# Weight-rounding work re-placed on ScalarE and GpSimd, and a row broadcast done by a plain matmul, in a two-block transformer kernel

## The chip, the cores and the metric

The kernel runs on one core of a Trainium2 chip. The metric is the device time of one execution in microseconds (us), as the median of several runs. TensorE does the matrix products, VectorE and ScalarE the elementwise work, GpSimd (POOL in the rows) part of the preparation of the weights, and SyncE issues the weight loads.

## The reference

The input is 512 tokens of width 1024 and 256 memory tokens, all in float32. The first block applies this layer twice; the second applies its own layer twice.

```python
def _layer(x, mem, ...):                      # first block, DEPTH = 2
    proj = x @ w_in
    ...                                       # four attention branches A, B, C, M
    gated = concat([ya*silu(ag), yb*silu(bg), yc*silu(cg), ym*silu(mg)])
    return _layer_norm(alpha * x + gated @ w_out, ln_gain, ln_bias)

def second_block(x, ...):                     # DEPTH = 2
    for l in range(DEPTH):
        p = rmsnorm(x, norm1[l]) @ w_in[l]
        y_f = fourier_mix(u, w_fourier[l], b_fourier[l])
        y_a = windowed_gqa(q, k, v, sink[l])
        mix = concat([rmsnorm(y_f, ...), rmsnorm(y_a, ...)])
        x = x + mix @ w_o[l]
        h = rmsnorm(x, norm2[l])
        up = dwconv_centred(h @ w_up[l], conv_w[l], conv_b[l])
        gate, val = up[..., :D_FF], up[..., D_FF:]
        x = x + (silu(gate) * val) @ w_down[l]
```

Branch M attends to the memory tokens: its keys and values are `mem @ w_mem_kv[l]`, 512 columns wide, which arrive in two weight chunks of 256 columns.

## The kernel before

**Split products.** Activations lie transposed in SBUF (features on partitions, 512 tokens along the free axis). Each float32 operand of a large product is split into a rounded part and a remainder (`xh`, `xl` and `w_hi`, `w_lo`), and `r3` (its matmuls are at L495) does three matmuls for one product: remainder by rounded, rounded by remainder, rounded by rounded. A projection of one 128-column tile is 8 x 3 = 24 matmuls of 512 columns, and most weight chunks hold two tiles, 48 matmuls.

**The weight stream.** All weights come as one sequence of chunks, in the order of their use. Chunk c lives in slot c % 2 of three buffers of two slots each. Four engines pass it on, each with its queue in program order:

1. SyncE loads it into `w_stage` once the split of chunk c-2 is done (`w_split`).
2. ScalarE rounds it into `w_hi` (`round_chunk`, L974, or `round_weights`, L1308, of the same form). It waits for the load and for TensorE's first matmul of chunk c-1 (`w_used`), which shows that slot c % 2 is free.
3. GpSimd writes `w_lo = w_stage - w_hi` (L481), in 1 or in 8 pieces, and signals `w_split`.
4. TensorE waits for `w_split` in `begin_chunk`.

`segments()` says for each stretch of chunks who rounds (`by_act` True: ScalarE; False: GpSimd, L471, multiplying by a row of ones) and in how many pieces GpSimd works (`PIECES` = 8). Before the change GpSimd rounds only the first two chunks of the second block.

Where ScalarE's calls stand in its program is written out by hand between its other work. The places that matter here:

- At the end of layer 0 of the first block it rounds the last output-projection chunks (`b1_chunk(0, 14..16)`), then the two memory chunks of layer 1 (chunks 19 and 20: `mem_chunk(1, 0)` and `mem_chunk(1, 1)`), then does its part of the layer norm.
- TensorE at that place does the output projection (chunks 15 to 18), `memory(1,0,0)`, the mean, the broadcast of the mean, `memory(1,0,1)`, `memory(1,1,0)` (the first use of chunk 20), the variance, the broadcast of the inverse deviation, `memory(1,1,1)`, and then the projections of layer 1. `memory` is 24 matmuls of 256 columns.
- At the start of each feed-forward part of the second block (chunks `b2_chunk(l, 13)` on, one pair of gate and value tiles each; here the first is called F0, the next F1, F2) TensorE does gate and value of F0, the sum of squares, gate of F1, the broadcast of the norm, value of F1, and then F2 in a loop. ScalarE rounds F1, takes the square root (`norm_std`), rounds F2 = `b2_chunk(l, 15)`, and only then starts `glu(0, 0)`: the middle convolution tap of gate and value of F0 (L1318, after VectorE has normed them, L1806), SiLU (L1323), rounding of the product (L1325).
- In the loop over the rest, `glu` of tile f rounds the chunk of tile f+2 behind its two taps.
- In the last down projection of a layer (8 chunks, one output tile each) `prepare_norm(k)` squares and rounds tile k of the new activations on ScalarE (L1293, L1294), once VectorE has added it (L1788). The first two chunks of the next layer are rounded in the same loop, the first of them before `prepare_norm(6)`.

**Broadcasts.** `spread` (L620) turns four columns of per-token values into a row repeated on all 128 partitions: per 128 tokens one TensorE transpose of the column, broadcast to 128 x 128. It is called 16 times: in each layer of the first block twice for the latent norms and once each for mean and deviation, and in each layer of the second block for two norms of the residual (`inv_bc`) and two of the mix (`yf_bc`, `ya_bc`). `mean` (L611) sums over partitions with matmuls of one column: four matmuls per tile. `rotate` (L637) is one plain float32 matmul of 512 columns.

Of the kernel before, what the change touches and what calls it, by code (L numbers as in the profile page):

```python
# [51 lines left out]
def b1_chunk(l, k):  # L52
    return 2 * k if l == 0 and k < 2 else l * B1_CHUNKS + 2 + k
# [6 lines left out]
def segments():  # L60

    marks = [(0, True, 1), (b1_chunk(0, AHEAD // 2), True, PIECES), (b1_chunk(1, 0), True, 1),
             (b1_chunk(1, AHEAD // 2), True, PIECES), (b2_chunk(0, 0), False, PIECES), (b2_chunk(0, 2), True, PIECES), (b2_chunk(0, 13), None, 0)]
    segs = [(c, end - c, SLOT, "mixed", c, by_act, pieces) for (c, by_act, pieces), (end, _, _) in zip(marks, marks[1:])]
    for l in range(DEPTH):
        if l:
            row = b2_chunk(0, 13) + 13 * (l - 1)
            segs.append((b2_chunk(l, 0), 2, SLOT, "mixed", row, True, 1))
            segs.append((b2_chunk(l, 2), 11, SLOT, "mixed", row + 2, True, PIECES))
        c = b2_chunk(l, 13)  # L70
        for n, (f0, nf) in enumerate(HALVES):
            early = 2 if n == 0 else 0
            if early:
                segs.append((c, early, UP_WIDTH, "up", l * FT, True, PIECES))
            segs.append((c + early, nf - early, UP_WIDTH, "up", l * FT + f0 + early, True, 1))
            segs.append((c + nf, KD, nf * P, f"down{n}", l * KD, True, 1))
            c += nf + KD
    return segs
# [155 lines left out]
def build(nc, dram, out):  # L234
# [3 lines left out]
    with ctx:  # L238
# [248 lines left out]
        def _(pe):  # L487
# [128 lines left out]
            def spread(name, r, col):  # L616

                o = acquire(name)
                for t in range(TT):
                    ins = nc.tensor.transpose(o[:, t * P:t * P + P], r[:, col + t:col + t + 1].to_broadcast([P, P]), ident[:, :])  # L620
# [332 lines left out]
        def _(act):  # L953
# [89 lines left out]
            for l in range(DEPTH):  # L1043
# [133 lines left out]
                if ahead:  # L1177
                    for half in range(2):
                        round_chunk(mem_chunk(l + 1, half))
# [29 lines left out]
            for l in range(DEPTH):  # L1209
# [92 lines left out]
                round_chunk(b2_chunk(l, 15), UP_WIDTH)  # L1302
# [8 lines left out]
                for h, (f0, nf) in enumerate(HALVES):  # L1311
                    def glu(i, first, width):
                        for s in range(2):
# [6 lines left out]
                            if first > 0 or s > 0 or h > 0:  # L1320
                                round_weights(i, c0 + first + s + 2, width)
# [20 lines left out]
                for k in range(KD):  # L1342
                    if k + 2 < KD:
                        round_weights(0, c0 + 2 + k, nf * P)
                    if l + 1 < DEPTH:
                        if k + 2 == KD:
                            round_chunk(b2_chunk(l + 1, 0))
                        prepare_norm(lambda k: ("down", l, 1, k), "g1", l + 1, k)
                        if k + 1 == KD:
                            round_chunk(b2_chunk(l + 1, 1))  # L1350
# [638 lines left out]
```

## Time and profile before

| | before |
|---|---|
| median of 3 runs | 1822.33 us (1821.32 to 1823.3) |
| profiled execution, time | 1822.33 us |
| profiled execution, span | 1820.4 us |
| TensorE matmul busy | 1737.6 us, 95% of the span |
| VectorE / ScalarE / GpSimd busy | 43% / 39% / 37% |
| mean granted TensorE clock | 0.97 |

The span is the stretch that the profiler shows; the execution's own time is 1.9 us more. TensorE's records overlap, so its pace is read from starts, not from durations. The granted clock is 1.00 at 2.4 GHz and 0.50 at 1.2 GHz.

### The profile page before, as it was taken

Reading aid. Unit: us, or ns where it says so; the run is one execution under the profiler, and the core shown is the slowest. Engines: PE = TensorE matmul, PEld = TensorE weight load, DVE = VectorE, ACT = ScalarE, POOL = GpSimd, SP = SyncE. Lnnn points to the kernel's source line nnn. Section 1 sums busy time; section 2 is a strip of 40 time slices with the busy share of each in tenths; the row PEclk is TensorE's granted clock in tenths of the full one; section 3 lists DMA queues with packets and bytes.
Section 4 is the critical chain, followed back from the end, with each engine's and each line's share of the span. In section 5 each row is a group of like instructions: output and inputs, shape, how many; then the busy total and the mean of one; then the engine's idle time right before and its main releaser. Section 6 shows DMA issues by size and latency. Waiting matters only on the chain.

```text
span 1820.4 us, 24531 instructions
## 1 busy us (share of the span) xinstructions
PE 1737.6 (95%) x9020; PEld 1366.9 (75%) x9020; DVE 775.2 (43%) x1470; ACT 704.8 (39%) x1138; POOL 678.1 (37%) x523
## 2 busy tenths in 40 slices
PE   6999999999899979989999999999997999999999
PEld 5775568787566767867888888878885888888887
DVE  7226464402646264454455114432455354402541
ACT  4434452524445152554443223333355344312431
POOL 3432215442311642324444344344231544344433
PEclk9999999999999979999999999999998999999999
DMA  6211103222110211122222222222111222223222
GB/s 257 94 71 34 61 24 116 93 93 71 47 47 24 83 46 61 57 71 70 93 93 81 90 106 94 88 96 99 65 53 42 93 93 92 90 95 107 100 68 93
DMA packets 24896, 148.02 MB, mean 81 GB/s; under 512 B 3185, under 2 KB 3569, under 8 KB 10737
## 3 DMA queue, kind: packets, MB, share of 16 engines
q1 hardware_dynamic: 22128, 140.13, 22.0%
q10 hardware_dynamic: 2688, 6.82, 1.0%
q8 instruction: 52, 0.85, 0.2%
q14 instruction: 28, 0.22, 0.0%
HBM read 144.84 MB, written 2.10 MB: 81 GB/s over the span
## 4 chain that ended last, share of the span: by engine, by line
PE 66%; issue 20%; POOL 7%; DVE 3%; ACT 2%; DMA 1%; POOLq 0%; ACTq 0%; DVEq 0%
PE ring L495 57%; POOL w_lo L481 7%; PE scores L543 2%; PE ring L567 2%; PE outs L557 2%; PE ring L581 1%; PE ring L637 1%; DMA xt<-in_x 1%; PE ring L874 1%; ACT probs L1019 1%; DVE g L1670 1%; PE ring L611 1%; DVE mix_l L1675 0%; ACT w_hi L974 0%; ACT xh L1201 0%
## 5 line engine op out<-in xcount | busy, mean ns | idle before, releaser
L481 POOL TENSOR_TENSOR w_lo<-w_stage,w_hi 128x258 fp32r<-128x258 f32 (+5 forms) x503 | 666.7, 1355 | 1106.3 <-ACT w_hi L974 705.4
L495 PE MATMUL ring<-xh,w_lo 128*128 128x512 f32 x1296 | 520.1, 401 | 23.5 <-DVE w_lo L1377 10.7
L495 PE MATMUL ring<-xh,w_hi 128*128 128x512 f32 x1296 | 514.1, 397 | 0.0
L495 PE MATMUL ring<-xl,w_hi 128*128 128x512 f32 x1296 | 513.5, 396 | 0.0
L495 PEld LDWEIGHTS ring<-xh,w_lo 128*128 128x128 f32 x1296 | 245.7, 190 | 87.0 <-DVE w_lo L1377 10.7
L495 PEld LDWEIGHTS ring<-xh,w_hi 128*128 128x128 f32 x1296 | 245.7, 190 | 56.1
L495 PEld LDWEIGHTS ring<-xl,w_hi 128*128 128x128 f32 x1296 | 246.3, 190 | 53.3
L1308 ACT ACTIVATE w_hi<-w_stage 128x2048 fp32r<-128x2048 f32 (+2 forms) x70 | 116.6, 1666 | 158.7 <-PE ring L495 158.7
L974 ACT ACTIVATE w_hi<-w_stage 128x2064 fp32r<-128x2064 f32 (+2 forms) x81 | 130.7, 1623 | 111.1 <-PE ring L495 110.5
L1318 ACT ACTIVATE g<-ring,convw 128x512 f32<-128x512 f32 x88 | 68.1, 778 | 245.6 <-DVE ring L1806 245.6
L1019 ACT ACTIVATE probs<-scores,neg_max 128x256 f32<-128x256 f32 (+2 forms) x192 | 96.0, 502 | 130.8 <-DVE neg_max L1463 27.0
L495 PE MATMUL ring<-act_l,w_hi 128*128 128x512 f32 x352 | 139.6, 397 | 0.0
L495 PE MATMUL ring<-act_h,w_lo 128*128 128x512 f32 x352 | 139.1, 395 | 0.0
L1788 DVE TENSOR_TENSOR xt<-xt,ring 128x512 f32<-128x512 f32 x48 | 33.0, 687 | 248.3 <-PE ring L495 248.3
L495 PE MATMUL ring<-act_h,w_hi 128*128 128x512 f32 x352 | 138.7, 394 | 0.0
L1806 DVE TENSOR_TENSOR ring<-ring,tmp 128x512 f32<-128x512 f32 x88 | 61.2, 699 | 172.2 <-PE ring L495 161.9
L1444 DVE COPY probs_t<-ring 128x256 f32<-128x256 f32 (+2 forms) x192 | 79.8, 456 | 36.0 <-PE ring L567 34.9
L495 PEld LDWEIGHTS ring<-act_h,w_lo 128*128 128x128 f32 x352 | 66.0, 188 | 17.1 <-DVE act_l L1819 0.7
L495 PEld LDWEIGHTS ring<-act_h,w_hi 128*128 128x128 f32 x352 | 66.0, 188 | 16.0
L495 PEld LDWEIGHTS ring<-act_l,w_hi 128*128 128x128 f32 x352 | 66.0, 188 | 15.7
L1463 DVE CUSTOM_DVE_ANT_0 scores<-scores,bias_r 128x128 f32<-128x128 f32 (+3 forms) x32 | 15.1, 514 | 136.1 <-PE scores L543 136.1
L567 PE MATMUL ring<-ident,probs 128*128 128x128 f32 x440 | 71.2, 291 | 0.0
(266 smaller groups left out, 2291.4 us busy)
## 6 DMA issues: line engine op xcount, KB each, us to landing
w_stage<-in_mixed SPq DMA_DIRECT2D x64, 1032.0 KB, 4.8
w_stage<-in_up SPq DMA_DIRECT2D x44, 1024.0 KB, 4.9
w_stage<-in_down SPq DMA_DIRECT2D x16, 768.0 KB, 4.2
w_stage<-in_down SPq DMA_DIRECT2D x16, 640.0 KB, 3.8
xt<-in_x ACTq DMA_DIRECT2D x4, 512.0 KB, 11.5
out_t<-xt ACTq DMA_DIRECT2D x8, 256.0 KB, 2.0
mem_f<-in_mem SPq DMA_DIRECT2D x1, 1024.0 KB, 9.7
bias_r<-in_relb SPq DMA_DIRECT2D x1, 1024.0 KB, 11.5
```

The lines of the kernel that those rows point to most:

```text
L481: ins = nc.gpsimd.tensor_tensor(w_lo[:, slot, cols], w_stage[:, slot, cols], w_hi[:, slot, cols].bitcast(F32), ALU.subtract)
L495: ins = nc.tensor.matmul(o, lhs, rhs, start=start, stop=stop, skip_group_check=True)
L543: nc.tensor.matmul(s_bank[it["par"]][:, 0:it["nb"] * P], q_of(it), k_of(it, l), start=True, stop=True, skip_group_check=True).then_inc(S(" ...
L557: ins = nc.tensor.matmul(o_bank[it["o"] % 2][lo:lo + 64, it["qt"] * P:it["qt"] * P + P], v_of(it, l, j), probs_t[:, it["par"], j * P:j * P ...
L567: ins = nc.tensor.transpose(o[:, j * P:j * P + P], probs[:, it["n"] % 3, j * P:j * P + P], ident[:, :])
L974: ins = A(w_hi[:, c % 2, first:last], w_stage[:, c % 2, first:last], ACT.Copy)
L1019: A(probs[:, n % 3, 0:w], s_bank[it["par"]][:, 0:w], ACT.Exp, bias=per_row(neg_max, it), scale=1.0 if it["branch"] == "M" else -1.0, accum ...
L1308: A(w_hi[:, c % 2, 0:width], w_stage[:, c % 2, 0:width], ACT.Copy).then_inc(S("w_hi_done"), 1)
L1318: A(g[:, 4 * s + 2 + v, :], bank((kind, l, f0 + first + s))[:, :], ACT.Identity, bias=convw[:, l, taps, 4 * v + 3:4 * v + 4], scale=convw[ ...
L1444: v.tensor_copy(probs_t[:, it["par"], 0:w], bank(("T", n))[:, 0:w]).then_inc(freed(("T", n)), 1)
L1788: v.tensor_tensor(xt[:, k, :], xt[:, k, :], bank(name)[:, :], ALU.add).then_inc(freed(name), 1)
L1806: v.tensor_tensor(bank(name)[:, :], bank(name)[:, :], tmp[:, 0, :], ALU.mult).then_inc(S("normed"), 1)
```

## The change

The change has four parts: the two memory chunks of layer 1 are rounded by GpSimd and no longer by ScalarE; the first two chunks of layer 1 of the second block are split in 8 pieces, and the first of them is rounded after `prepare_norm(6)`; F2 is rounded inside `glu(0, 0)` and no longer ahead of it; `spread` uses a plain float32 matmul against the identity for each transpose.

```diff
 def segments():
-    marks = [(0, True, 1), (b1_chunk(0, AHEAD // 2), True, PIECES), (b1_chunk(1, 0), True, 1),
+    marks = [(0, True, 1), (b1_chunk(0, AHEAD // 2), True, PIECES), (mem_chunk(1, 0), False, PIECES), (b1_chunk(1, 0), True, 1),
...
         if l:
             row = b2_chunk(0, 13) + 13 * (l - 1)
-            segs.append((b2_chunk(l, 0), 2, SLOT, "mixed", row, True, 1))
-            segs.append((b2_chunk(l, 2), 11, SLOT, "mixed", row + 2, True, PIECES))
+            segs.append((b2_chunk(l, 0), 13, SLOT, "mixed", row, True, PIECES))
...
                 for t in range(TT):
-                    ins = nc.tensor.transpose(o[:, t * P:t * P + P], r[:, col + t:col + t + 1].to_broadcast([P, P]), ident[:, :])
+                    ins = nc.tensor.matmul(o[:, t * P:t * P + P], r[:, col + t:col + t + 1].to_broadcast([P, P]), ident[:, :],
+                                           start=True, stop=True, skip_group_check=True)
...
                 if ahead:
-                    for half in range(2):
-                        round_chunk(mem_chunk(l + 1, half))
                     take_memory(l + 1, 0, 0)
...
                 round_chunk(b2_chunk(l, 14), UP_WIDTH)
                 norm_std(("ms", 2 * l + 1))
-                round_chunk(b2_chunk(l, 15), UP_WIDTH)
...
-                            if first > 0 or s > 0 or h > 0:
-                                round_weights(i, c0 + first + s + 2, width)
+                            round_weights(i, c0 + first + s + 2, width)
...
                     if l + 1 < DEPTH:
-                        if k + 2 == KD:
-                            round_chunk(b2_chunk(l + 1, 0))
                         prepare_norm(lambda k: ("down", l, 1, k), "g1", l + 1, k)
-                        if k + 1 == KD:
-                            round_chunk(b2_chunk(l + 1, 1))
+                        if k + 2 >= KD:
+                            round_chunk(b2_chunk(l + 1, k + 2 - KD))
```

## Rows read from the trace of the kernel before

**Rows 1.** The page, busy time of each engine and TensorE's granted clock in 40 slices.

```profile
PE 1737.6 (95%) x9020; PEld 1366.9 (75%) x9020; DVE 775.2 (43%) x1470; ACT 704.8 (39%) x1138; POOL 678.1 (37%) x523
...
PEclk9999999999999979999999999999998999999999
```

**Rows 2.** The chain that ended last, 880 to 1260 us: start, duration, what.

```profile
889.39 343.89 PE ring L495 x1483
...
1235.37 4.68 POOL w_lo L481
```

**Rows 3.** Timelines of ScalarE, GpSimd, TensorE, feed-forward start: start, us, idle before.

```profile
883.70 1.92 ACT L974 ACTIVATE w_hi<-w_stage 128x2048 fp32r<-128x2048 f32 x1
890.88 1.45 ACT L1318 ACTIVATE g<-ring,convw 128x512 f32<-128x512 f32 x2 [5.27 <-DVE ring L1806]
892.35 1.28 ACT L1323 ACT_TABLE_LOAD   x1
...
885.70 4.61 POOL L481 TENSOR_TENSOR w_lo<-w_stage,w_hi 128x2048 fp32r<-128x2048 f32 x1 [4.72 <-ACT w_hi L974]
...
894.80 0.39 PE L495 MATMUL ring<-xh,w_lo 128*128 128x512 f32 x1
```

**Rows 4.** Timelines of VectorE, ScalarE, GpSimd, TensorE, end of layer 0's down projection.

```profile
1233.07 0.69 DVE L1788 TENSOR_TENSOR xt<-xt,ring 128x512 f32<-128x512 f32 x1 [5.05 <-PE ring L495]
...
1233.36 1.94 ACT L974 ACTIVATE w_hi<-w_stage 128x2064 fp32r<-128x2064 f32 x1 [4.59 <-PE ring L495]
...
1240.78 0.63 ACT L1293 ACTIVATE g<-xt 128x512 f32<-128x512 f32 x1 [4.36 <-DVE xt L1788]
...
1241.93 1.92 ACT L974 ACTIVATE w_hi<-w_stage 128x2064 fp32r<-128x2064 f32 x1
...
1255.33 5.65 POOL L481 TENSOR_TENSOR w_lo<-w_stage,w_hi 128x258 fp32r<-128x258 f32 x8 [6.73 <-ACT w_hi L974]
...
1240.10 0.50 PE L495 MATMUL ring<-xh,w_lo 128*128 128x512 f32 x1
```

**Rows 5.** Timelines of ScalarE, GpSimd, TensorE, first block, end of both layers.

```profile
311.19 1.93 ACT L974 ACTIVATE w_hi<-w_stage 128x2064 fp32r<-128x2064 f32 x1 [9.07 <-PE ring L495]
...
337.73 0.26 ACT L1041 ACTIVATE stat<-ring,vec 128x4 f32<-128x4 f32 x1
...
313.19 6.10 POOL L481 TENSOR_TENSOR w_lo<-w_stage,w_hi 128x258 fp32r<-128x258 f32 x8 [4.43 <-ACT w_hi L974]
...
624.32 5.09 POOL L471 TENSOR_TENSOR w_hi<-w_stage,one_row 128x258 fp32r<-128x258 f32 x8 [3.10 <-PE ring L495]
...
321.84 0.28 PE L495 MATMUL ring<-mem_h,w_lo 128*128 128x256 f32 x1
...
329.91 0.39 PE L495 MATMUL ring<-w_hi,mem_l 128*128 128x256 f32 x1 [0.41 <-POOL w_lo L481]
...
332.83 3.63 PE L611 MATMUL ring<-ones,g 128*128 128x1 f32 x32
```

**Rows 6.** Timeline of TensorE, two broadcasts, a mean and a rotation.

```profile
888.79 0.60 PE L620 MATMUL scores<-ident,rtok 128*128 128x128 f32 x4
...
650.44 1.12 PE L620 MATMUL ring<-ident,rtok 128*128 128x128 f32 x4 [0.57 <-DVE rtok L1634]
...
324.65 0.95 PE L611 MATMUL ring<-ones,g 128*128 128x1 f32 x8
...
713.15 1.02 PE L637 MATMUL ring<-k,rot 128*128 128x512 f32 x2
```

**Rows 7.** Windows: us, busy of PE, PEld, DVE, ACT, POOL, clock, DMA; last, sum of four.

```profile
152.40:155.80 3.40, 1.38 (x4) 0.44 (x3) 3.33 (x6) 0.00 (x0) 0.00 (x0) 1.00 0.00 0
155.80:159.20 3.40, 3.40 (x12) 1.80 (x12) 2.68 (x6) 0.00 (x0) 0.00 (x0) 0.50 0.00 0
...
637.10:661.00 23.90, 16.42 (x58) 12.71 (x58) 16.89 (x27) 14.85 (x23) 5.30 (x7) 0.50 0.11 42
...
sum 44.30, PE 30.66 PEld 24.48 DVE 34.62 ACT 27.05 POOL 9.38; mean PE 7.66 PEld 6.12 DVE 8.65 ACT 6.76 POOL 2.35
```

## The prediction

> **What bounds the kernel now.** I read the page first. TensorE is busy for 95% of the span and no other engine passes 43%; its clock is full almost everywhere [rows 1]. Next comes the chain that ended last. In the feed-forward parts it is one run of TensorE matmuls, 343.89 us without a break [rows 2], broken only where GpSimd's `w_lo` of the second block's layer 1 comes just before TensorE's next chunk. So the kernel is bound by TensorE's queue, and what counts is each place where TensorE would wait for a weight chunk. A wait added in such a stretch is not given back. Then I read the timelines around the edited places [rows 3 to 5], the form of the broadcasts [rows 6], and windows for the clock [rows 7]. The sum is made against the profiled execution, 1822.33 us, which is also the median of the runs.
>
> **F2 rounded inside `glu(0, 0)`, two layers.** Before, ScalarE rounds F2 at 883.70, GpSimd splits it from 885.70 for 4.61 us and is done at 890.31, and TensorE takes it at 894.80: a slack of 4.5 us. After, the rounding stands behind the two taps of F0, and these wait for the norm, which comes from the broadcast behind gate of F1. The taps start at 890.88, and the next work of ScalarE can start 1.35 us later (its next instruction, a table load, stands at 892.35) [rows 3]. So: 892.2, plus 1.9 us of rounding, plus 0.1 us of hand-over (as from 885.62 to 885.70), plus 4.6 us of split, makes 898.9 against 894.8. TensorE waits 4.1 us. A slower broadcast moves both sides alike. Layer 1 has the same order and the same durations (this pattern stands twice in the trace, once in the rows). Two layers: 8.2 us. ScalarE gains nothing from it: the 1.92 us leave a gap in which it waits 5.27 us for VectorE [rows 3]. What is queued behind the moved rounding is the SiLU of F0 and with it VectorE's norm of F1, late by 1.9 us; these set the rounding of F3, but TensorE needs F3 only 11 us after F2, which is now late too, so nothing more is exposed. The load of F4 waits for F2's split, about 9 us later than before, and is still needed two chunks later; it is hidden. Bounds for the wait: 3.5 us if the rounding can start under the tail of the taps, 4.6 us if the split slows by a tenth, as splits in pieces do (5.65 and 6.10 us) [rows 4, 5].
>
> **First chunk of layer 1, second block.** TensorE ends the down projection at about 1239.87 (its last start in the timeline, 1239.64, plus its pace of 0.23) and starts the chunk at 1240.10, so it already waits about 0.2 us: the slack is used up. After, `prepare_norm(6)` goes ahead. VectorE's add ends at 1233.76; the two ScalarE instructions take 1.15 us from the first start to the next instruction's (1240.78 to 1241.93, for the next tile) [rows 4]. The rounding starts at 1234.94, not 1233.36: 1.6 us late. The split in 8 pieces takes 5.65 us where one piece takes 4.68 [rows 2, 4]: 1.0 us more. Sum: 2.55 us. It is on TensorE's path whole. The second chunk is ready by 1251 and needed at 1254.5: its pieces cost nothing. Bounds 1.6 to 3.5 us, from pieces that cost nothing to pieces of 6.10 us plus the slip.
>
> **Memory chunks on GpSimd.** ScalarE gives up two roundings of 1.93 us, at 311.19 and about 11 us later, both ahead of waits on TensorE and VectorE: no gain on the path. The same form of work stands at the end of the other layer: rounding 5.09 us, split 6.10 us, together with the hand-over of 0.1 us 11.3 us. Chunk 19 can start when the old rounding did, 311.2, and is ready at 322.5; TensorE wants it at 321.84 (the first start of `memory(1,0,0)`) [rows 5]: a wait of 0.7 us. Chunk 20 needs its slot, freed by TensorE's first matmul on chunk 19, so GpSimd starts at 322.8 and is ready near 334.0. TensorE was there at 329.5 and waited 0.41 us; with the first wait and the slower broadcast ahead of it, it is there near 330.6 and waits 3.4 us. Behind it stand `memory(1,1,0)`, 2.9 us, and the variance, 3.63 us, to 340.6. ScalarE took the square root at 337.73 [rows 5]; now it takes it at about 340.7. This is 3.0 us on the layer norm, which everything in layer 1 waits for. It includes the broadcast of the mean. The cover that could hide some is VectorE's centring chain, which ends about 1.5 us ahead of that variance. Bounds: 1.5 us (GpSimd's two steps at 10.0 us) and 5 us (at 12.5 us, with VectorE's sums slowed).
>
> **Broadcasts.** A spread takes 0.60 us for four transposes, the last record alone 0.27: starts are 0.11 us apart. In the code a mean of one tile is four plain matmuls and leaves 8 records; a rotation is one and leaves 2. So a plain float32 matmul is two records, and a rotation's are 0.43 us apart for 512 columns, 0.107 for 128. Their weight loads lie under them, as the 8 records of a mean, which are all loads, take 0.95 us, 0.11 each. A spread becomes 8 x 0.11 = 0.88 us and not 0.44: 0.44 us more, or 0.88 at the half clock (650.44: 1.12 us) [rows 6]. Of 16 spreads, the four in attention sit before a VectorE chain that holds up TensorE by 2.0 us a little later: 1.0 us for the four. One mean is in the sum above. One mean and two deviations at the half clock: 2.7. Four norms of the residual in dense TensorE work: 1.8. Of the two pairs of the mix only the first of each delays: 0.9. Sum 6.4 us. Bounds 2.5 us (only the norms and mix) and 13 us (weight loads not hidden, so each record costs 0.22).
>
> Here a rule of the Trainium skill speaks too. TensorE: Matmul & The Clock Gate, section Terms, says that the transpose mode of TensorE is 4 times faster for float32. By it a spread would be 1.76 us where the transposes take 0.44, 1.3 us more each and some 17 us in the sum; these rows differ with it, since a plain matmul of 128 columns comes out at 0.21 us and a transpose at 0.11, so I do not use it.
>
> **The clock.** Between 152.4 and 155.8 TensorE was busy 1.38 of 3.4 us, and the next 3.4 us were granted 0.50 [rows 7]. Waits of 4.1 us in a full-clock stretch should bring the same: 3.4 us at half clock lose 1.7 us. I charge it fully for the two feed-forward waits (3.4), and by about two thirds or three quarters for the shorter ones (1.1 at 1240, 1.3 at 334). Bounds: nothing, or twice as much.
>
> **Sum.** 8.2 + 2.55 + 3.0 + 6.4 + 5.8 = 26 us: 1822.3 + 26 = **1848.3 us**, 1.4% slower.
>
> **The rivals.**
>
> - *Waits without the clock, broadcasts half hidden* (chance 0.12). The waits are 13.7 us by program order, but the clock stays full and the spreads cost 2.5: 16 us, 1838.5. For it: the wait of 2.7 us at 1240 is short, and TensorE's work around it is dense.
> - *Everything at its upper bound* in the broadcasts (0.10): weight loads of the new form are not hidden beside 128 columns. Four records more become 13 us in place of 6.4, and with some clock more it is 1857 to 1860. Against it: the 0.11 us of the mean's records.
> - *The clock gives it back*, the other sign (0.04). TensorE runs at half clock for 23.9 us around the last layer norm; with three shorter such stretches (at 336.7, 821.4 and 1398.2) that have spreads in or just before them, it is 44.3 us [rows 7]. If the plain matmuls held the clock up there, at most 22 us would come back, and if the new waits then cost no clock either (5.8 us), the result is 1848.3 - 27.8 = 1820.5. It decides from about 44 us of half clock removed. Against it: the rows in the long stretch are waits for VectorE, which no matmul of 0.9 us fills. The rule behind it is that of TensorE: Matmul & The Clock Gate, Part 4, that transposes do not count as TensorE being busy; this case's trace before can't show it, as it has no plain broadcast.
> - *No change* (0.03): F2's move is hidden. It would need the norm to reach the taps before 886.8 (890.88 less 4.1), while the broadcast that feeds it starts at 888.79 [rows 3, 6]. I see no way there but keep the rest of the chance for errors in my reading.
>
> The likeliest case has 0.71. A measurement of this kernel can tell about 0.2% (3.6 us) from no change. Slower 0.94, same 0.03, faster 0.03. The range: down to 1836 it takes in the case without clock loss, with the memory part at its lower bound too; up to 1859 the case of unhidden weight loads.
>
> **What would show it.** In the trace after: TensorE idle ahead of F2 for 4.1 us in both layers, ended by GpSimd's `w_lo`; the first chunk of layer 1 of the second block with an idle of about 2.8 us before it; `memory(1,1,0)` starting after an idle of 3.4 us that `w_lo` ends, after GpSimd's rounding in 8 records of 0.6 us; spreads in 8 records over 1.0 us; and a half-clock stretch behind each feed-forward wait. The prediction is wrong if the clock holds after these waits (then near 1842), if GpSimd's 16 pieces for a chunk run well under 11 us there, or if TensorE finds a later wait that swallows some of it, most of all in attention, where VectorE and ScalarE also set the pace.

## The result, and the profile after

| | before | after |
|---|---|---|
| median of 4 runs each | 1822.82 us (1821.32 to 1825.53) | 1851.49 us (1846.31 to 1853.43) |
| ratio after to before | | 1.0151, interval 1.0126 to 1.0176 |
| profiled execution, time / span | 1822.33 / 1820.4 us | 1850.35 / 1848.4 us |
| mean granted clock, profiled execution | 0.970 | 0.968 |

Of all executions in this document one, in the first experiment below, took 5465.65 us, some three times the others, and is left out of its median and its ratio.

The changed kernel is 1.5% slower, 28.7 us by the medians and 28.0 by the two profiled executions. The forecast was 1848.3, range 1836 to 1859. The changed kernel's lines have moved a little: `r3` is now L494, `w_lo` L480, the GpSimd rounding L470, `spread` L619.

The page after, the rows that answer to [rows 1]:

```profile
PE 1750.2 (95%) x9084; PEld 1379.2 (75%) x9084; DVE 776.8 (42%) x1470; ACT 701.2 (38%) x1136; POOL 692.2 (37%) x553
...
PEclk9999989899998979999999999999999999999999
```

The 64 new PE instructions are the broadcasts (16 x 4 records more). TensorE's busy time grew by 12.6 us only and the span by 28.0: more than half of the loss is time in which TensorE does nothing. Nothing in these averages says where; that takes the timelines.

The start of the feed-forward part of layer 0, after, which answers to [rows 3] (ScalarE, GpSimd, TensorE; start, us, idle before):

```profile
898.70 1.45 ACT L1315 ACTIVATE g<-ring,convw 128x512 f32<-128x512 f32 x2 [7.77 <-DVE ring L1800]
900.04 1.91 ACT L1305 ACTIVATE w_hi<-w_stage 128x2048 fp32r<-128x2048 f32 x1
901.96 1.28 ACT L1319 ACT_TABLE_LOAD   x1
...
902.02 4.52 POOL L480 TENSOR_TENSOR w_lo<-w_stage,w_hi 128x2048 fp32r<-128x2048 f32 x1 [13.68 <-ACT w_hi L1305]
...
902.38 0.40 PE L494 MATMUL ring<-xh,w_hi 128*128 128x512 f32 x1
906.68 0.79 PE L494 MATMUL ring<-xh,w_lo 128*128 128x512 f32 x1 [3.90 <-POOL w_lo L480]
```

Read it downwards: the taps end, the rounding of F2 starts at 900.04 and not, as before, 11 us ahead of TensorE's need; the split follows at 902.02; TensorE has issued the last matmul of F1 at 902.38 (free at 902.61 by its pace of 0.23) and takes F2 at 906.68. The wait is 4.07 us. The table load is now behind the rounding. The first matmul takes 0.79 where it took 0.39 [rows 3]: the clock is half by then. Windows over the last 3.4 us ahead of that, the half-clock stretch, the same stretch at the first chunk of layer 1, and the memory product (us; PE busy and instructions; granted clock; DMA share; GB/s):

```profile
902.30:905.70 3.40, 0.47 (x3) 1.00 0.00 0
905.70:912.50 6.80, 5.82 (x14) 0.50 0.46 154
1257.30:1264.10 6.80, 5.88 (x14) 0.50 0.44 158
332.20:339.10 6.90, 5.42 (x26) 0.51 0.45 154
```

TensorE is busy for 5.82 us at half clock behind the F2 wait, work that would take 2.9 us at full clock by the ratio of the clocks. The starts agree: the 48th matmul of F2 starts 13.57 us behind the first, and 10.76 us before the change.

The end of layer 0's down projection, after (answers to [rows 2, 4]); VectorE, ScalarE, GpSimd, TensorE:

```profile
1247.79 0.69 DVE L1782 TENSOR_TENSOR xt<-xt,ring 128x512 f32<-128x512 f32 x1 [5.05 <-PE ring L494]
...
1249.67 1.91 ACT L974 ACTIVATE w_hi<-w_stage 128x2064 fp32r<-128x2064 f32 x1
...
1251.66 6.51 POOL L480 TENSOR_TENSOR w_lo<-w_stage,w_hi 128x258 fp32r<-128x258 f32 x8 [6.10 <-ACT w_hi L974]
...
1254.36 0.39 PE L494 MATMUL ring<-act_h,w_hi 128*128 128x512 f32 x1
1258.22 0.79 PE L494 MATMUL ring<-xh,w_lo 128*128 128x512 f32 x1 [3.47 <-POOL w_lo L480]
```

The rounding comes 1.88 us behind the start of VectorE's add (before: 0.29), the split takes 6.51 us and not 4.67, and TensorE waits 3.63 us (1254.59 to 1258.22) where it waited 0.2.

The memory chunks, after (answers to [rows 5]); GpSimd, TensorE, ScalarE:

```profile
310.18 5.10 POOL L470 TENSOR_TENSOR w_hi<-w_stage,one_row 128x258 fp32r<-128x258 f32 x8 [2.47 <-PE ring L494]
315.36 6.10 POOL L480 TENSOR_TENSOR w_lo<-w_stage,w_hi 128x258 fp32r<-128x258 f32 x8
...
321.52 0.39 PE L494 MATMUL ring<-mem_h,w_lo 128*128 128x256 f32 x1 [0.51 <-POOL w_lo L480]
322.05 4.96 POOL L470 TENSOR_TENSOR w_hi<-w_stage,one_row 128x258 fp32r<-128x258 f32 x8 [0.59 <-PE ring L494]
...
325.80 1.16 PE L619 MATMUL ring<-ident,stat 128*128 128x128 f32 x8 [0.42 <-DVEq L1617]
...
327.09 6.53 POOL L480 TENSOR_TENSOR w_lo<-w_stage,w_hi 128x258 fp32r<-128x258 f32 x8
...
333.68 0.58 PE L494 MATMUL ring<-w_hi,mem_l 128*128 128x256 f32 x1 [3.92 <-POOL w_lo L480]
338.96 3.71 PE L610 MATMUL ring<-ones,g 128*128 128x1 f32 x32
...
342.71 0.27 ACT L1041 ACTIVATE stat<-ring,vec 128x4 f32<-128x4 f32 x1 [1.82 <-PE ring L610]
```

Chunk 19 costs TensorE 0.51 us. Chunk 20 is ready 23.44 us after GpSimd began (310.18 to 333.62) and TensorE waits 4 us. The product behind takes 5.3 us (333.68 to 338.96) where it took 2.9 [rows 5]. From the moment the first rounding starts to the square root are 32.5 us, and 26.5 before (311.19 to 337.73): 6.0 us.

### The profile page after: what moved, and what is told of

Same layout as the page of the kernel before. It is cut to its first block, busy times and chain, and to the rows that moved or that the text cites. A ratio compares the mean times of both kernels' runs of the same rounds, so it can differ in the third digit from the quotient of the medians.

```text
span 1848.4 us, 24688 instructions
## 1 busy us (share of the span) xinstructions
PE 1750.2 (95%) x9084; PEld 1379.2 (75%) x9084; DVE 776.8 (42%) x1470; ACT 701.2 (38%) x1136; POOL 692.2 (37%) x553
## 4 chain that ended last, share of the span: by engine, by line
PE 50%; issue 31%; POOL 11%; DVE 3%; ACT 3%; DMA 1%; POOLq 0%; ACTq 0%; DVEq 0%
PE ring L494 38%; POOL w_lo L480 11%; PE scores L542 3%; PE ring L566 2%; PE outs L556 2%; PE ring L580 1%; PE ring L637 1%; DMA xt<-in_x 1%; ACT probs L1019 1%; PE ring L874 1%; DVE g L1664 1%; PE ring L610 1%; ACT w_hi L974 1%; POOL w_hi L470 1%; DVE mix_l L1669 0%
## 5 line engine op out<-in xcount | busy, mean ns | idle before, releaser
L480 POOL TENSOR_TENSOR w_lo<-w_stage,w_hi 128x258 fp32r<-128x258 f32 (+5 forms) x517 | 670.7, 1330 | 1116.6 <-ACT w_hi L974 691.1
L494 PE MATMUL ring<-xh,w_lo 128*128 128x512 f32 x1296 | 522.3, 403 | 36.0 <-POOL w_lo L480 14.5
L494 PE MATMUL ring<-xh,w_hi 128*128 128x512 f32 x1296 | 515.4, 398 | 0.0
L494 PE MATMUL ring<-xl,w_hi 128*128 128x512 f32 x1296 | 515.1, 397 | 0.0
L494 PEld LDWEIGHTS ring<-xh,w_lo 128*128 128x128 f32 x1296 | 246.9, 191 | 100.3 <-issue 15.5
L494 PEld LDWEIGHTS ring<-xh,w_hi 128*128 128x128 f32 x1296 | 246.7, 190 | 56.5
L494 PEld LDWEIGHTS ring<-xl,w_hi 128*128 128x128 f32 x1296 | 247.3, 191 | 53.6
L1305 ACT ACTIVATE w_hi<-w_stage 128x2048 fp32r<-128x2048 f32 (+2 forms) x72 | 120.5, 1673 | 158.7 <-PE ring L494 158.7
L974 ACT ACTIVATE w_hi<-w_stage 128x2064 fp32r<-128x2064 f32 (+2 forms) x77 | 123.0, 1607 | 88.2 <-PE ring L494 87.9
L494 PE MATMUL ring<-act_l,w_hi 128*128 128x512 f32 x352 | 139.7, 397 | 0.0
L494 PE MATMUL ring<-act_h,w_lo 128*128 128x512 f32 x352 | 139.1, 395 | 0.0
L494 PE MATMUL ring<-act_h,w_hi 128*128 128x512 f32 x352 | 138.5, 394 | 0.0
L1800 DVE TENSOR_TENSOR ring<-ring,tmp 128x512 f32<-128x512 f32 x88 | 61.2, 699 | 183.0 <-PE ring L494 173.1
L494 PEld LDWEIGHTS ring<-act_h,w_lo 128*128 128x128 f32 x352 | 66.0, 188 | 17.2 <-DVE act_l L1813 0.7
L494 PEld LDWEIGHTS ring<-act_h,w_hi 128*128 128x128 f32 x352 | 66.0, 188 | 16.0
L494 PEld LDWEIGHTS ring<-act_l,w_hi 128*128 128x128 f32 x352 | 66.0, 188 | 15.6
```

Source lines behind the costliest of these rows:

```text
L480: ins = nc.gpsimd.tensor_tensor(w_lo[:, slot, cols], w_stage[:, slot, cols], w_hi[:, slot, cols].bitcast(F32), ALU.subtract)
L494: ins = nc.tensor.matmul(o, lhs, rhs, start=start, stop=stop, skip_group_check=True)
L974: ins = A(w_hi[:, c % 2, first:last], w_stage[:, c % 2, first:last], ACT.Copy)
L1305: A(w_hi[:, c % 2, 0:width], w_stage[:, c % 2, 0:width], ACT.Copy).then_inc(S("w_hi_done"), 1)
L1800: v.tensor_tensor(bank(name)[:, :], bank(name)[:, :], tmp[:, 0, :], ALU.mult).then_inc(S("normed"), 1)
```

## The experiments

Twelve kernels ran, in three groups of four. The kernels of a group share their runs of the kernel before, 23 to 27 of them, median 1822.97, 1822.52 and 1824.23 us. For each I give the median, its excess over that median, and the ratio with its interval; 0.001 of the ratio is 1.8 us.

### One part of the change alone (first group)

**F2 alone**, on the kernel before:

```diff
                 norm_std(("ms", 2 * l + 1))
-                round_chunk(b2_chunk(l, 15), UP_WIDTH)
...
-                            if first > 0 or s > 0 or h > 0:
-                                round_weights(i, c0 + first + s + 2, width)
+                            round_weights(i, c0 + first + s + 2, width)
```

> Only the move of F2's rounding into glu(0, 0), two layers; all else as before. Theory of waits: TensorE idles 4.1 us ahead of F2 in each layer, ended by GpSimd's w_lo, and the stretch at half clock behind it costs 2 to 3 us more, as the trace after shows; together 12 to 14 us over before. Rival (the waits cost what program order gives and the clock is a side effect that changes nothing): 8.2 us. Rival (it is hidden): under 2 us.

Measured: 1834.81 us, +11.8 (five executions), ratio 1.0058 (1.0042 to 1.0074). The wait before F2 is [3.91 <-POOL w_lo] in this trace too. The half-clock stretch behind it is 3.4 us long and not 6.8. A window inside it:

```profile
899.40:902.70 3.30, 3.30 (x10) 0.50 0.95 315
```

TensorE is busy in all of it. What follows: this part is the largest, and its clock loss here, 1.65 us, is the 1.7 of the prediction. In the trace each layer costs 5.8 us. In the changed kernel the stretch was twice as long behind a wait of the same length. So the clock's price for one and the same wait is not a constant. Why the stretch was longer there was not tested.

**Both edits at the end of the down projection alone** (eight pieces for the first two chunks, and the first of them behind `prepare_norm(6)`):

```diff
-            segs.append((b2_chunk(l, 0), 2, SLOT, "mixed", row, True, 1))
-            segs.append((b2_chunk(l, 2), 11, SLOT, "mixed", row + 2, True, PIECES))
+            segs.append((b2_chunk(l, 0), 13, SLOT, "mixed", row, True, PIECES))
...
-                        if k + 2 == KD:
-                            round_chunk(b2_chunk(l + 1, 0))
                         prepare_norm(lambda k: ("down", l, 1, k), "g1", l + 1, k)
-                        if k + 1 == KD:
-                            round_chunk(b2_chunk(l + 1, 1))
+                        if k + 2 >= KD:
+                            round_chunk(b2_chunk(l + 1, k + 2 - KD))
```

> Only the first two chunks of layer 1 of the second block: 8 pieces, and the rounding behind prepare_norm(6). Theory of waits: one idle of 3.4 to 3.6 us where there was 0.2, and 2 to 3 us of half clock behind it: 4 to 6 us over before. Rival (my sum on record, pieces at 5.65 us and most of the clock not lost): 2.5 to 3.6 us.

Measured: 1827.97 us, +5.0, ratio 1.0025 (1.0015 to 1.0035).

**Both memory chunks on GpSimd alone:**

```diff
-    marks = [(0, True, 1), (b1_chunk(0, AHEAD // 2), True, PIECES), (b1_chunk(1, 0), True, 1),
+    marks = [(0, True, 1), (b1_chunk(0, AHEAD // 2), True, PIECES), (mem_chunk(1, 0), False, PIECES), (b1_chunk(1, 0), True, 1),
...
-                    for half in range(2):
-                        round_chunk(mem_chunk(l + 1, half))
                     take_memory(l + 1, 0, 0)
```

> Only the two memory chunks of layer 1 rounded by GpSimd. Theory of waits: waits of about 0.7 and 3.5 to 4 us in TensorE, the second with half clock behind it that stretches memory(1,1,0): 4 to 6 us over before. Rival (VectorE's centring chain covers it, as ScalarE and not TensorE set the square root before): under 2 us.

Measured: 1831.05 us, +8.1, ratio 1.0037 (1.0023 to 1.0052). More than forecast; taken up again below.

**The plain matmuls in `spread` alone:**

```diff
-                    ins = nc.tensor.transpose(o[:, t * P:t * P + P], r[:, col + t:col + t + 1].to_broadcast([P, P]), ident[:, :])
+                    ins = nc.tensor.matmul(o[:, t * P:t * P + P], r[:, col + t:col + t + 1].to_broadcast([P, P]), ident[:, :],
+                                           start=True, stop=True, skip_group_check=True)
```

> Only the 16 broadcasts as plain float32 matmuls. My pricing: 8 records 0.11 us apart, 0.44 us more each at full clock, 0.9 at half: 4 to 7 us over before. Rival (the rule that the transpose form is 4 times faster): 1.3 us more each at full clock, about 17 us in all. Rival (plain matmuls hold the clock up where transposes do not): below before, and fewer stretches at 0.50 around the layer norms.

Measured: 1824.27 us, +1.3, ratio 1.0007 (0.9994 to 1.0019). Each broadcast did get longer by what was forecast, and still almost nothing arrives. The granted clock of these executions was 0.969 to 0.975, median 0.974; that of the runs of before in the same group 0.967 to 0.971, median 0.970.

The four excesses add up to 26.2 us by the medians and 23 by the ratios, against 28.7 and 27.5 (23 to 32) for the whole change. The parts explain the whole within its interval.

### The price of the half clock (second and third group)

**The changed kernel with fillers:** 17 matmuls without use, 0.23 us each, in TensorE's queue behind the hidden projection of F1. They stand in the wait for F2 and do not shorten it.

```diff
                         proj(("val", l, 1), (c + 1) % 2, 1)
+                        wait_taken(pe, ("ms", 2 * l + 1))
+                        for n in range(17):
+                            nc.tensor.matmul(banks[4][:, :], wtile(w_hi, (c + 1) % 2, n % KD, 0), xh[:, n % KD, :],
+                                             start=True, stop=True, skip_group_check=True)
```

> The changed kernel with 17 matmuls of 512 columns and no use for their result, put into the queue of TensorE between the hidden projection of F1 and that of F2, in both layers; nothing else differs. In the changed kernel TensorE waits 4.07 us there for the low part of F2 and then runs at half clock for 6.8 us. Theory: the stall costs its own length and, on top, what the half clock takes, some 2.8 us in each layer, because TensorE has nothing to do while it waits. The fillers (17 times 0.23 us = 3.9 us) stand in the wait, so the wait costs the same, no half-clock stretch follows, and the time is about 5.6 us under the changed kernel's 1851.5: 1845 to 1848. Rival one: the granted clock is given by something other than the idle time, the half-clock stretch stays or moves elsewhere, and the time is that of the changed kernel, 1851, or up to 2 us above it where the fillers outlast the wait. Rival two: the stretch moves only by some microseconds and half is gained: 1849.

Measured: 1846.94 us (1843.36 to 1848.04), 4.5 under the changed kernel; ratio to before 1.0126 (1.0110 to 1.0142). The fillers in the timeline of TensorE, layer 0, and the first matmul of F2 behind them:

```profile
902.71 4.11 PE L933 MATMUL scores<-xh,w_hi 128*128 128x512 f32 x17
906.88 0.49 PE L494 MATMUL ring<-xh,w_lo 128*128 128x512 f32 x1
```

and the windows of the fillers and of what follows them:

```profile
902.70:906.80 4.10, 4.10 (x18) 1.00 0.00 0
906.80:913.60 6.80, 6.74 (x30) 1.00 0.44 154
```

F2 starts 0.2 us later than without them (906.88, 906.68), but the next 6.8 us are granted 1.00 and not 0.50 and hold 30 matmuls and not 14. The gain shows in VectorE's norm of F2's value tile, here first without fillers (L1800) and then with them (L1804):

```profile
920.67 0.70 DVE L1800 TENSOR_TENSOR ring<-ring,tmp 128x512 f32<-128x512 f32 x1 [4.79 <-PE ring L494]
```

```profile
918.19 0.70 DVE L1804 TENSOR_TENSOR ring<-ring,tmp 128x512 f32<-128x512 f32 x1 [4.46 <-PE ring L494]
```

Counted from the norm ahead of the taps (897.96 and 898.06), it came 2.6 us earlier in layer 0, and 2.5 in layer 1. The data came no earlier; only TensorE's standing still was taken away, and with it the half clock went. By the medians this is 4.5 of the 5.6 us expected. In the two profiled executions only 2.4 of the 5.0 us arrive: what layer 0 gained was lost again between 1380 and 1420 us, where the kernel with fillers was granted 0.68 for the first 10 us and the changed kernel 1.00. The two intervals of the ratios overlap too, so I made the test again:

**F2 alone, with the same fillers:**

> The kernel before with the move of F2's rounding alone (that run was 1835.2 us) and, as in the run with fillers on the changed kernel, 17 matmuls of 512 columns without use in TensorE's queue between F1 and F2, in both layers. Theory: of the 6.2 us that the move costs in each layer, 4.1 are the wait and 2.0 the half clock behind it; the fillers take the half-clock stretches away and leave the wait: 1835.2 less 4, so 1830.5 to 1832. Rival: the 4.5 us that the fillers gave in the changed kernel were the luck of where other half-clock stretches fell; then 1834 to 1836.

Measured: 1833.06 us (1829.19 to 1836.83), +8.8, ratio 1.0048 (1.0032 to 1.0064), against +11.8 and 1.0058 without them. In its trace the stretch behind F2 is at full clock, and each layer costs 4.3 us, counted between the same two norms, where F2 alone had 5.8. The median alone lies between the two expectations and the ratios' intervals overlap; it is the traces that show it: 4.3 is the wait with the end of the fillers, 1.5 the clock, and in the changed kernel the fillers won back 2.6 and 2.5.

**Fillers in a layer norm of the kernel before**, where TensorE is at half clock: 14 behind the broadcast of the mean in layer 1, 4 in each of the three places between the sums of the variance, 3 before the wait for the inverse. That is 29, as the code calls `hold(4)` three times, and not the 21 that the expectation names.

```diff
                 spread(("mean_bc", l), stat, 0)
+                if not ahead:
+                    hold(14)
...
+                    if k > 0 and not ahead:
+                        hold(4)
...
+                if not ahead:
+                    hold(3)
                 pe.wait_ge(S("ln_inv"), l + 1)
```

> The kernel before with 21 matmuls of 512 columns and no use for their result, put into TensorE's queue in the last layer norm of layer 1: 14 behind the broadcast of the mean, 4 between the pairs of sums of the variance, 3 ahead of the wait for the inverse of the deviation. There TensorE is mostly idle and its granted clock is half: the 32 products of the variance take 7.08 us where at full clock the same 32 take 3.63. Theory: the half clock follows the idle time, matmuls in it hold the full clock, and the sums and what follows gain 2 to 4 us: 1819 to 1821 against 1822.8. Rival one: VectorE sets the pace of that norm and the clock costs nothing there: 1822.8. Rival two: the fillers stand in front of the sums that are wanted and delay them by a microsecond or more: 1824.

Measured: 1824.56 us, +2.0, ratio 1.0004 (0.9994 to 1.0015). The clock was full from 644.7 to 655.0, but the last sum came later than without fillers: VectorE's reciprocal stood 1.25 us further behind. The sums of the variance, before:

```profile
642.80 7.08 PE L611 MATMUL ring<-ones,g 128*128 128x1 f32 x32 [3.27 <-DVE g L1605]
```

and the last of them with fillers:

```profile
649.97 1.17 PE L626 MATMUL scores<-xh 128*128 128x512 f32 x4
650.98 0.95 PE L611 MATMUL ring<-ones,g 128*128 128x1 f32 x8
```

The sums of one tile fell from some 1.8 us to 0.95, and the square root was waiting for TensorE, so the clock was wanted. But four fillers put 1.0 us ahead of the next sums, so that a tile took as long as before, and the 14 held the first sums up by 1.9 us (from the broadcast of the mean to them 6.26 us, before 4.38). The second rival of the expectation is right: these fillers stood in front of wanted work. Whether fewer of them would gain something was not tested. This was the one attempt at a kernel faster than both; none of the twelve is by more than the noise.

### The down projection: two small edits, more than their sum

**Eight pieces alone** (the first diff hunk of the part above):

> The kernel before with one part of the change at the end of layer 0's down projection: the first two rounded chunks of layer 1's second block have their low part subtracted in eight pieces instead of one; their order, and everything else, stays. Theory: eight pieces take about 6.5 us where one takes 4.6, so the first low part comes 1 to 1.9 us later, and the wait of TensorE that was there anyway grows by that: 1824 to 1826 against 1822.8. The rest of the 5.0 us of the whole part of the change (1828.0) is the order: the rounding of the first chunk stands behind the preparation of the layer norm. Rival: the pieces are the larger part, because the longer wait is also what brings the half clock: 1826.5 to 1828. A second rival: TensorE starts on the first pieces as they come and the pieces cost nothing: 1822.8.

Measured: 1825.31 us, +2.8, ratio 1.0009 (0.9999 to 1.0018).

**The order alone** (the second hunk):

> The kernel before with the other half of the change at the end of layer 0's down projection alone: the rounding of layer 1's first chunk stands behind the preparation of tile 6 for the layer norm; the split stays in one piece. Both halves were 1828.0 us, 5.0 over before, the pieces alone 1825.3, 2.8 over. Theory: the rounding is 1.6 us late, the wait grows by 1.6, and a small part of a half clock follows: 1824.4 to 1825.5; the two halves add up. Rival: each half alone is below what brings the half clock and only both together pay for it, so this one is at 1823 to 1824.

Measured: 1823.42 us, 0.8 under the before of its group, ratio 0.9993 (0.9982 to 1.0003). By the ratios the two halves give 1.6 and -1.3 us, and both together 4.6 (2.7 to 6.4). The traces show it at the place itself: from VectorE's add at 1233 to its work at 1264 us (times of before) the pieces cost 1.0 us, the order 1.5, both together 5.0. The rival of the last expectation is right: they don't add up. Pieces alone, GpSimd, TensorE, VectorE:

```profile
1235.74 5.64 POOL L480 TENSOR_TENSOR w_lo<-w_stage,w_hi 128x258 fp32r<-128x258 f32 x8 [4.54 <-ACT w_hi L973]
...
1241.43 0.51 PE L494 MATMUL ring<-xh,w_lo 128*128 128x512 f32 x1 [1.04 <-POOL w_lo L480]
...
1241.03 0.89 DVE L1498 TENSOR_TENSOR g<-g 128x512 f32<-128x512 f32 x1
1241.85 0.74 DVE L1507 SCALAR_TENSOR_TENSOR xl<-xt,vec,xh 128x512 fp32r<-128x512 f32 x1
```

Order alone, GpSimd, TensorE, VectorE:

```profile
1235.50 4.62 POOL L481 TENSOR_TENSOR w_lo<-w_stage,w_hi 128x2064 fp32r<-128x2064 f32 x1 [6.10 <-ACT w_hi L974]
...
1240.18 0.50 PE L495 MATMUL ring<-xh,w_lo 128*128 128x512 f32 x1 [1.58 <-POOL w_lo L481]
...
1239.24 1.44 DVE L1497 TENSOR_TENSOR g<-g 128x512 f32<-128x512 f32 x1
```

Both:

```profile
1236.21 6.51 POOL L480 TENSOR_TENSOR w_lo<-w_stage,w_hi 128x258 fp32r<-128x258 f32 x8 [6.10 <-ACT w_hi L973]
...
1242.77 0.50 PE L494 MATMUL ring<-xh,w_lo 128*128 128x512 f32 x1 [3.47 <-POOL w_lo L480]
...
1239.94 1.05 DVE L1496 TENSOR_TENSOR g<-g 128x512 f32<-128x512 f32 x1
1240.91 1.21 DVE L1505 SCALAR_TENSOR_TENSOR xl<-xt,vec,xh 128x512 fp32r<-128x512 f32 x1
```

TensorE's idle is 1.04, 1.58 and 3.47 us. Alone, the pieces are done at 1241.38, about when VectorE starts the sums over the new tile. With the order changed too, the split starts 1.6 us nearer to them; six of its eight pieces start 0.70 us apart, and the last two, beside VectorE, take 1.20 and 1.17. That makes 6.51 of 5.64, and VectorE's two instructions take 1.05 and 1.21 where they take 0.89 and 0.74. With the order alone the one-piece split keeps its 4.62 us, and it is VectorE that waits: its first sum takes 1.44 us in place of 0.68. Neither half alone has a half-clock stretch behind the wait; with both, 3.4 us at 1243.6 are granted 0.50. A rule of the Trainium skill agrees with these rows: SBUF — State Buffer, section Who interferes with whom, has a VectorE instruction with two inputs in SBUF contend with a GpSimd instruction that reads SBUF. The slow ones (L1496, L1505) have two such inputs, while the add L1785, with one input in PSUM (`ring`), takes 0.69 us beside the split as it does without it.

### The memory chunks: which of the two, and how much is clock

**Chunk 19 alone on GpSimd**, chunk 20 back with ScalarE:

```diff
-    marks = [(0, True, 1), (b1_chunk(0, AHEAD // 2), True, PIECES), (mem_chunk(1, 0), False, PIECES), (b1_chunk(1, 0), True, 1),
+    marks = [(0, True, 1), (b1_chunk(0, AHEAD // 2), True, PIECES), (mem_chunk(1, 0), False, PIECES), (mem_chunk(1, 1), True, PIECES), (b1_chunk(1, 0), True, 1),
...
+                    round_chunk(mem_chunk(l + 1, 1))
                     take_memory(l + 1, 0, 0)
```

> The kernel before with the earlier of the two memory chunks alone rounded by GpSimd and its low part in eight pieces; the later one stays with ScalarE as before. In the run with both of them the time was 8.1 us over that of before; its trace put 0.96 us at the broadcast of the mean and the rest at the wait for the later chunk and behind it. Theory: the wait for the later chunk, with the half clock behind it, is all but some 1 us of that; with one chunk moved the time is 1823 to 1825. Rival: the earlier chunk already holds TensorE up and brings the half clock for the block: 1827 to 1829.

Measured: 1822.84 us, +0.3, ratio 1.0001 (0.9992 to 1.0010). TensorE waits 0.54 us for chunk 19 in its trace and nothing of that arrives at the end. So the 8.1 us are chunk 20, which GpSimd can't start on before TensorE has begun chunk 19. By the traces 6.5 us arise between 317 and 339 us with both chunks, and 0.8 with chunk 19 alone; the rest of the 8.1 comes later, in small steps, and was not followed.

**Both on GpSimd, with fillers before chunk 20:**

```diff
+                if l == 1 and half == 1 and t == 0:
+                    for n in range(42):
+                        nc.tensor.matmul(o[:, 0:MEM], mem_h[:, n % KD, 0:P], mem_h[:, n % KD, :], start=True, stop=True, skip_group_check=True)
                 if t == 0:
                     begin_chunk(c)
```

> The kernel before with the move of both memory chunks to GpSimd alone (that run was 1831.0 us) and 42 matmuls of 256 columns without use (42 x 0.117 = 4.9 us) in TensorE's queue ahead of the wait for the later chunk, which was 5.0 us. Theory: the wait stays, the half clock behind it (24 matmuls of the memory product at 0.213 us in place of 0.117, 2.3 us) goes, and the time is 1828 to 1829.5. Rival: the layer norm behind is paced by VectorE and ScalarE, so full clock in the memory product only makes TensorE wait longer for them: 1830.5 to 1831.5. It can't fall to the 1822.8 of before by either, as the wait of 5.0 us is left.

Measured: 1830.87 us, +6.6, ratio 1.0037 (1.0023 to 1.0051), the same ratio as without fillers. Its timeline, GpSimd and TensorE:

```profile
326.76 7.05 POOL L481 TENSOR_TENSOR w_lo<-w_stage,w_hi 128x258 fp32r<-128x258 f32 x8
...
328.81 5.19 PE L786 MATMUL ring<-mem_h 128*128 128x256 f32 x42
336.78 4.91 PE L611 MATMUL ring<-ones,g 128*128 128x1 f32 x32
```

and the windows of the memory product and of the first and last part of the variance behind it:

```profile
333.90:336.80 2.90, 2.90 (x26) 1.00 0.64 182
336.80:338.80 2.00, 2.00 (x21) 1.00 0.67 277
338.90:341.60 2.70, 2.70 (x14) 0.50 0.00 0
```

The product is back at 2.9 us. But now the variance runs into a half-clock stretch and takes 4.91 us where it took 3.63 [rows 5]: the fillers gave 2.4 us and 1.3 of it went again, one product later. Counted from GpSimd's first start, the square root comes after 31.8 us here (309.91 to 341.73), after 32.9 without fillers (308.96 to 341.89), after 32.5 in the changed kernel and after 26.5 before. So the net price of the half clock in this run is 1.1 us, and both theories were half right.

The count also shows the cover. The product starts 23.5 us after the first rounding in the changed kernel (310.18 to 333.68) and 18.7 before (311.19 to 329.91): 4.8 us later. It takes 2.4 us more. That makes 7.2, of which 6.0 reach the square root. The difference is ScalarE's table load ahead of the square root, before:

```profile
336.43 1.28 ACT L1041 ACT_TABLE_LOAD   x1
```

It ended at 337.71, and the variance was over at 336.46 (332.83 + 3.63 [rows 5]): 1.25 us in which TensorE could be late for nothing.

### What the new broadcasts do to the clock

**Every transpose twice, no plain matmul:**

```diff
-                for t in range(TT):
+                for t in 2 * list(range(TT)):
                     ins = nc.tensor.transpose(o[:, t * P:t * P + P], r[:, col + t:col + t + 1].to_broadcast([P, P]), ident[:, :])
```

> The kernel before with every transpose of each of the 16 row broadcasts done twice into the same place, and no plain matmul: TensorE's time in a broadcast doubles as it does with the plain matmuls (some 0.44 us more each, 0.9 at half clock), but it is spent in transposes. The run with the plain matmuls was 1824.3 us, 1.3 over before, where the added instructions alone would be 6.4 by my reckoning. Theory one: the added time is absorbed, mostly in attention, by waits for VectorE and ScalarE that were there anyway, whatever kind of instruction it is; then this kernel is also at 1824 to 1825. Rival: the plain matmuls cost 6 us and win 5 back by holding TensorE's clock up, which transposes do not; then this kernel is at 1827 to 1829.

Measured: 1824.13 us against 1824.23, ratio 1.0005 (0.9992 to 1.0018). The broadcast of the norm in this kernel, and under it the same one with plain matmuls:

```profile
890.43 1.04 PE L620 MATMUL scores<-ident,rtok 128*128 128x128 f32 x8
```

```profile
890.71 1.05 PE L620 MATMUL scores<-ident,rtok 128*128 128x128 f32 x8
```

A plain float32 matmul of 128 columns costs what two transposes cost. Both kernels come out alike in time, and both have a higher granted clock than the runs of before beside them: 0.970 to 0.975 here (median of before 0.968), 0.969 to 0.975 with plain matmuls (0.970). What such a difference is worth shows in the runs of before themselves: the 25 of this group go from 1820.09 us at 0.971 to 1830.47 at 0.965, and a straight line through them falls by 1.3 us for 0.001 (1.2 in the other two groups). The 0.004 of the first group would be some 5 us, which with the 1.3 us measured makes 6.3, near the 16 x 0.44 = 7.0 that the broadcasts add. Runs of the same clock say so too: at 0.970 and 0.971 all runs of before are between 1820.1 and 1823.5 us, those with doubled transposes between 1826.8 and 1828.6, the two with plain matmuls 1827.4 and 1828.2. So the likeliest reading is that the added work is paid in full and the clock gives it back, whatever kind of instruction fills the time. What is shown is only that the kind makes no difference; which half-clock stretches became shorter, and whether slack took a part, was not measured. A rule in TensorE: Matmul & The Clock Gate, Part 4, in the Trainium skill, that transposes do not count as TensorE being busy in the same way, would have made this kernel slower than the one with plain matmuls; these runs show no such difference.

## Why the prediction was right, and where its terms were off

The direction, the size and the places of the waits came out, but that 1848.3 is so close to 1851.5 owes something to two errors of opposite sign. The step that failed is "Broadcasts", 6.4 us, of which 1.3 (-1.1 to 3.5) arrived; the step "The clock", 5.8 us, was about 5 too small.

- **F2's waits, 8.2 us: right.** 4.07 us in layer 0, from the steps as forecast: taps, 1.91, 0.1, 4.52.
- **First chunk of layer 1, 2.55 us: too small.** The wait grew by 3.4. The lateness of the rounding, 1.6, was right. The pieces were taken at 5.65 us from a split that ran beside nothing; here the same edit pushes it under VectorE's sums and it takes 6.51. The bound of 3.5, made for that, held.
- **Memory, 3.0 us: nearly right.** The first wait was 0.51 (0.7 forecast) and next to harmless, as the run with chunk 19 alone shows (+0.3 us). The product behind chunk 20 started 4.8 us later (4.1 forecast), since the second split took 6.53 us and not 6.10. With the table load's 1.25 us as cover that is 3.5 without clock. The cover was named wrongly: I took it for VectorE's centring, it was ScalarE's table load; its size was in the square root's row all the same.
- **Broadcasts, 6.4 us: mis-sized.** The instruction price was right to a hundredth: 1.05 us where 0.60 + 0.44 was forecast [rows 6]. That all of it reaches the end was wrong, as was leaving the clock out of this term. The rival "the clock gives it back" had this mechanism, but gave it 22 us and plain matmuls as the condition; some 5 arrived, and transposes do it as well. The rule weighed there, transposes four times faster (17 us), is refuted by 1.05 us beside 1.04 for twice the transposes.
- **The clock, 5.8 us: too small.** For the feed-forward parts 1.7 each was forecast. F2 alone lost that in its window (1.65), the changed kernel 2.9 in the stretch, and its two layers cost 6.9 and 6.8 us, 5.6 more than the waits. At the first chunk of layer 1 TensorE was busy for 5.88 us at half clock, 2.9 lost and not 1.1. In the memory product 2.4, not 1.3. The upper bound, twice as much, was needed.

By the traces: 8.1 + 3.4 + 3.5 for the waits and 5.6 + 2.9 + 2.4 for the clock are 25.9 us of the 28.0, so that 2 are left for the broadcasts and for where other half-clock stretches happened to fall. Set against the forecast: the broadcasts 5.1 us too much (by their own run), the clock 5.1 too little, the two waits behind the down projection and the memory chunks 1.4 too little.

The other rivals: without clock loss (1838.5) fell, the fillers show the loss; the upper bound from unhidden weight loads fell with the 1.05 us; "no change" fell with the 4.07.

## What to carry to other kernels

Where one engine is busy 95% of the time, ask of each producer step that is moved how much slack its consumer has, and add up the steps from the trace: that gave the F2 wait to 0.03 us. Then ask two things more. Does the step now run beside another engine's work that it didn't meet before? That turned 5.64 into 6.51 us, and two edits that cost 1.0 and 1.5 us alone at their place into 5.0 together. And what does the idle TensorE cost behind the wait, and who stands right behind it? The half clock cost 1.5 to 2.9 us where matmuls follow matmuls and 1.1 net in the memory stage. Fillers give it back only where they stand in a wait: in the last layer norm they stood ahead of wanted sums and cost more than the full clock gave.

## What the runs showed of the hardware

- The same wait of 4 us brought 3.4 us at half clock in one kernel and 6.8 in another. Idle time of TensorE has no fixed price in clock; 1.7 was the lower of the two.
- Matmuls without use, standing in a wait, keep the clock full behind it: 30 matmuls in 6.8 us, not 14. In the memory stage the half clock then came one product later.
- The runs of one kernel differ with the granted clock: 1820.09 us at 0.971, 1830.47 at 0.965. So the granted clock of each run is worth reading beside its time before a difference of 0.2% is believed.
- A split in eight pieces on GpSimd took 5.64, 6.51 and 7.05 us for the same bytes, the longer ones beside VectorE's sums over two SBUF tiles. One piece took 4.62 beside such a sum, and the sum took 1.44 in place of 0.68.
